# A hybrid decoder trunk: state columns, square sums and the order of work in the mixer

### Which function is being tuned?

```python
def mlstm_chunkwise(q, k, v, i_pre, f_pre):
    ...
    q = chunks(q)
    k = chunks(k) * (Dh ** -0.5)
    v = chunks(v)
    log_i = chunks(i_pre)
    log_f = jax.nn.log_sigmoid(chunks(f_pre))
    b = jnp.cumsum(log_f, axis=-1)
    g = b[..., -1]

    a = g[..., None] - b + log_i
    m_loc = jnp.max(a, axis=-1)
    w = jnp.exp(a - m_loc[..., None])
    C_loc = jnp.einsum('bhcl,bhcld,bhcle->bhcde', w, k, v)
    n_loc = jnp.einsum('bhcl,bhcld->bhcd', w, k)
    ...
    _, (C_prev, n_prev, m_prev) = lax.scan(step, init, xs)
    ...
    d_log = b[..., :, None] - b[..., None, :] + log_i[..., None, :]
    d_log = jnp.where(causal, d_log, -jnp.inf)
    m_inter = b + m_prev[..., None]
    m_comb = jnp.maximum(m_inter, jnp.max(d_log, axis=-1))
    s_w = jnp.exp(d_log - m_comb[..., None]) * jnp.einsum('bhcld,bhcsd->bhcls', q, k)
    inter_scale = jnp.exp(m_inter - m_comb)
    num = (jnp.einsum('bhcls,bhcse->bhcle', s_w, v)
           + inter_scale[..., None] * jnp.einsum('bhcld,bhcde->bhcle', q, C_prev))
    den = jnp.sum(s_w, axis=-1) + inter_scale * jnp.einsum('bhcld,bhcd->bhcl', q, n_prev)
    h = num / jnp.maximum(jnp.abs(den), jnp.exp(-m_comb))[..., None]
    return jnp.moveaxis(h, 1, 3).reshape(B, S, H, Dh)

def hybrid_mixer(h, w_in, ml_b_if, ml_norm_g, rg_conv_w, rg_conv_b, rg_w_a, rg_b_a,
                 rg_w_x, rg_b_x, rg_lam, rg_norm_g, w_out):
    z = h @ w_in
    ...
    ht = mlstm_chunkwise(q.reshape(shp), k.reshape(shp), v.reshape(shp),
                         if_pre[..., :ML_HEADS], if_pre[..., ML_HEADS:])
    ht = _rms(ht) * ml_norm_g.astype(jnp.float32).reshape(ML_HEADS, ML_HEAD_DIM)
    y_ml = jax.nn.sigmoid(o.astype(jnp.float32)) * ht.reshape(B, S, ML_WIDTH)

    xc = causal_depthwise_conv(rx, rg_conv_w, rg_conv_b)
    hr = rg_lru(xc, rg_w_a, rg_b_a, rg_w_x, rg_b_x, rg_lam)
    y_rg = hr * jax.nn.gelu(rgate.astype(jnp.float32), approximate=True)
    y_rg = _rms(y_rg) * rg_norm_g.astype(jnp.float32)

    y = jnp.concatenate([y_ml, y_rg], axis=-1).astype(h.dtype)
    return y @ w_out

def reference(...):
    h = x
    for l in range(DEPTH):
        h = h + hybrid_mixer(rmsnorm(h, norm_mix_g[l]), w_in[l], ...)
        u = rmsnorm(h, norm_ffn_g[l])
        j = l // 2
        if l % 2 == 0:
            h = h + swiglu(u, ffn_w_gate[j], ffn_w_up[j], ffn_w_down[j])
        else:
            h = h + moe_swiglu(u, moe_w_router[j], moe_w_gate[j], moe_w_up[j], moe_w_down[j])
    return rmsnorm(h, norm_final_g)
```

### What does the change do?

- The values lie in rows of 129 columns for each head, the last one 1.0, set once by GpSimd. The state product (L1392) and the products of the queries with the state (L1404) are 129 columns wide and give the sum of the keys and its product with the queries as the last column; the eight separate one-column products (L1394, L1406) are gone. The state goes to banks 4 and 5, and its copy to SBUF stands behind the square root on ScalarE.
- The state product is issued behind projection unit 8, not ahead of it.
- The row of log input gates is spread over the partitions by eight transposes of a broadcast column, where VectorE built eight diagonal matrices and TensorE multiplied them by ones.
- The product of queries and keys starts with heads 0 and 1 as soon as the first half of the keys is copied out, and waits for the second half ahead of head 2.
- The squares of the recurrent rows are done by ScalarE, not GpSimd; VectorE adds the four blocks into one, and two one-column products replace eight.
- VectorE does the low part of the recurrent rows ahead of the low part of unit 13 and of the gain, and the product with the output gate ahead of the low parts of units 14 and 15. ScalarE copies the output gate's second half ahead of the high part of unit 14.

```diff
--- before.py
+++ after.py
@@ -122,7 +122,7 @@
         gain_row = sb("gain_row", [P, D])
         if_bias = sb("if_bias", [P, LAYERS, 2 * H])
-        arena = [sb(f"arena{i}", [P, 1024]) for i in range(4)]
+        arena = [sb(f"arena{i}", [P, 1024 if i != 2 else TT * H * (P + 1)]) for i in range(4)]
         x_pad = sb("x_pad", [P, KR, S + CONV_PAD])
         PROWS = LAYERS * (2 * KD + (TAPS + 5) * KR)
@@ -132,8 +132,8 @@
 
         with ExitStack() as tiles:
-            w_dec, kwc, decT, num_s, r_g, i_g = (tiles.enter_context(nc.sbuf_tensor(n, [P, 1024], F32))
-                                                 for n in ("w_dec", "kwc", "decT", "num_s", "r_g", "i_g"))
+            w_dec, decT, num_s, r_g, i_g, kwc = (tiles.enter_context(nc.sbuf_tensor(n, [P, 1024 + (H if n == "kwc" else 0)], F32))
+                                                 for n in ("w_dec", "decT", "num_s", "r_g", "i_g", "kwc"))
         with ExitStack() as output:
             yr = [output.enter_context(nc.sbuf_tensor(n, [P, 1024], F32R))[:, :].rearrange("p (k s) -> p k s", k=KR)
@@ -147,7 +147,10 @@
         num_s_half = lambda c: num_s[:, c * BANK:(c + 1) * BANK]
         kw_tok = kwc[:, 0:BANK].rearrange("p (h s) -> p h s", h=H)
-        c_st = kwc[:, BANK:2 * BANK].rearrange("p (h s) -> p h s", h=H)
+        c_st = kwc[:, BANK:BANK + H * (P + 1)]
+        v_heads = v_tok[:, :].rearrange("p (c h n) -> p c h n", c=TT, h=H)
+        pairs = lambda two: two.rearrange("p b (h n) -> p b h n", h=2)
+        num_pairs = lambda c: num_s_half(c).rearrange("p (b h n) -> p b h n", b=2, h=2)
         xc = xn[:, 0, :].rearrange("p (k s) -> p k s", k=KR)
         gate_g = xn[:, 1, :].rearrange("p (k s) -> p k s", k=KR)
...
@@ -177,7 +180,7 @@
         m_prev = cols(H)
         exp_in, exp_out = cols(4 * H), cols(4 * H)
-        den, n_st = cols(TT * H), cols(H)
+        den = cols(TT * H)
         qn = cols(H)
         hsq, hstd, hrstd = cols(TT * H), cols(TT * H), cols(TT * H)
...
...
@@ -438,6 +441,7 @@
             g.memset(eps_c, EPS)
             g.memset(zero8, 0.0)
+            g.memset(v_heads[:, :, :, P:], 1.0)
             g.memset(x_pad[:, :, 0:CONV_PAD], 0.0)
             pool_own.after(pool, g.memset(acausal[:, :], 0.0))
@@ -460,9 +464,6 @@
                 pool.wait_ge(gx_read, l + 1)
                 g.tensor_tensor(rv(i_g), rv(i_g), xc, ALU.mult).then_inc(ix_s, 1)
-
-                pool.wait_ge(y_s, l + 1)
-                g.tensor_tensor(r_g[:, :], i_g[:, :], i_g[:, :], ALU.mult).then_inc(ysq_s, 1)
                 if l == 0:
                     pool.wait_ge(gx_ps, 1)
@@ -590,7 +591,9 @@
                         ins = a.copy((qT, kT)[part - 1][:, second * BANK:(second + 1) * BANK], bank)
                     elif part == 3:
-                        ins = a.copy(by_tok(v_tok), tiles)
+                        for c in range(TT):
+                            ins = a.copy(v_heads[:, c, 2 * second:2 * second + 2, 0:P],
+                                         tiles[:, c, :].rearrange("p (h n) -> p h n", h=2))
                     elif part == 4:
                         ins = a.activation(gate_g[:, 2 * second:2 * second + 2, :], tiles, ACT.Gelu_apprx_tanh)
@@ -641,24 +644,24 @@
                     ins = a.copy(decT[:, c * BANK:(c + 1) * BANK], ps[:, 4 + c, :])
                 ins.then_inc(decT_s, 1)
-                act.wait_ge(c_ps, l + 1)
-                a.copy(c_st, ps[:, 3, :].rearrange("p (h s) -> p h s", h=H))
-                a.copy(n_st, ps[:, SM, 32:32 + H]).then_inc(c_s, 1)
 
                 act.wait_ge(sqrt_in, l + 1)
                 a.activation(kT[:, :], kT[:, :], ACT.Sqrt).then_inc(sqrt_out, 1)
+                act.wait_ge(c_ps, l + 1)
+                a.copy(c_st.rearrange("p (b n) -> p b n", b=2), ps[:, 4:6, 0:2 * (P + 1)]).then_inc(c_s, 1)
                 evac(8)
                 hi(base + 12)
...
                 act.wait_ge(hsq_s, l + 1)
                 a.activation(hstd, hsq, ACT.Sqrt, bias=eps_c, scale=1.0 / DH).then_inc(hstd_s, 1)
-                evac(10)
 
                 act.wait_ge(yrg_s, l + 1)
                 a.copy(yr[0], rv(kT)).then_inc(yr_hi, 1)
+                a.activation(r_g[:, :], i_g[:, :], ACT.Square).then_inc(ysq_s, 1)
+                evac(10)
+                evac(11)
                 hi(base + 14)
-                evac(11)
                 hi(base + 15)
 
@@ -891,9 +894,7 @@
                 dve.wait_ge(cum_ps, l + 1)
                 own(v.tensor_copy(b_cum, ps[:, SM, 16:16 + TT * H]))
-                own(v.tensor_tensor(c2(r_in), ig, c2(b_cum), ALU.subtract))
-                v.tensor_tensor(decT[:, :].rearrange("p (n s) -> p n s", s=P), bc(ident[:, :], 1, [P, TT * H, P]),
-                                bc(r_in, 2, [P, TT * H, P]), ALU.mult).then_inc(diag_s, 1)
+                v.tensor_tensor(c2(r_in), ig, c2(b_cum), ALU.subtract).then_inc(r_in_s, 1)
 
                 dve.wait_ge(proj_out, l * MIX_UNITS + 2)
@@ -918,6 +919,7 @@
 
                 own(v.tensor_scalar(m_run[:, 0:H], cmax[:, 0:H], 0.0, None, ALU.max))
+                dve.wait_ge(r_in_s, l + 1)
                 v.tensor_copy(sel_in[:, 0:H], m_run[:, 0:H])
                 v.tensor_copy(sel_in[:, H:2 * H], b_cum[:, 0:H]).then_inc(sel_s, 1)
@@ -964,8 +966,10 @@
                 dve.wait_ge(numer_ps, l + 1)
                 isc = exp_out[:, H:2 * H]
-                v.tensor_tensor(qn, ps[:, SM, 36:36 + H], isc, ALU.mult)
-                own(v.tensor_tensor(hv(num_s_half(1)), hv4(ps[:, 4, :]), bc(isc, 2, [P, H, P]), ALU.mult))
+                across = pairs(ps[:, 4:6, 0:2 * (P + 1)])
+                two = lambda t: t.rearrange("p (b h) -> p b h", b=2)
+                v.tensor_tensor(two(qn), across[:, :, :, P], two(isc), ALU.mult)
+                own(v.tensor_tensor(num_pairs(1), across[:, :, :, 0:P], bc(two(isc), 3, [P, 2, 2, P]), ALU.mult))
                 v.tensor_tensor(num_s_half(1), ps[:, 7, :], num_s_half(1), ALU.add)
                 own(v.tensor_tensor(den[:, H:2 * H], den[:, H:2 * H], qn, ALU.add))
@@ -975,7 +979,6 @@
                 own(v.tensor_tensor(decT[:, :], num_s[:, :], num_s[:, :], ALU.mult))
                 v.tensor_reduce(hsq, decT[:, :].rearrange("p (n s) -> p n s", s=P), AX.X, ALU.add).then_inc(hsq_s, 1)
-                lo(base + 13)
                 dve.wait_ge(proj_out, l * MIX_UNITS + 10)
                 v.tensor_tensor(rv(i_g), rv(kT), gate_g, ALU.mult).then_inc(y_s, 1)
@@ -987,14 +990,18 @@
                 own(v.tensor_tensor(num_s[:, :].rearrange("p (n s) -> p n s", s=P), num_s[:, :].rearrange("p (n s) -> p n s", s=P),
                                     bc(hrstd, 2, [P, TT * H, P]), ALU.mult))
+                dve.wait_ge(yr_hi, l + 1)
+                v.tensor_tensor(yr[1], rv(kT), yr[0].bitcast(F32), ALU.subtract).then_inc(yr_lo, 1)
+                lo(base + 13)
                 nv = num_s[:, :].rearrange("p (c n) -> p c n", c=TT)
                 own(v.tensor_tensor(nv, nv, bc(gain_row[:, l * ML:(l + 1) * ML], 1, [P, TT, ML]), ALU.mult))
-                dve.wait_ge(yr_hi, l + 1)
-                v.tensor_tensor(yr[1], rv(kT), yr[0].bitcast(F32), ALU.subtract).then_inc(yr_lo, 1)
+                dve.wait_ge(ysq_s, l + 1)
+                own(v.tensor_tensor(r_g[:, 0:2 * S], r_g[:, 0:2 * S], r_g[:, 2 * S:], ALU.add))
+                v.tensor_tensor(r_g[:, 0:S], r_g[:, 0:S], r_g[:, S:2 * S], ALU.add).then_inc(ysum_s, 1)
+                dve.wait_ge(proj_out, (l + 1) * MIX_UNITS)
+                v.tensor_tensor(num_s[:, :], num_s[:, :], sig_o[:, :], ALU.mult).then_inc(yml_s, 1)
                 lo(base + 14)
                 lo(base + 15)
-                dve.wait_ge(proj_out, (l + 1) * MIX_UNITS)
-                v.tensor_tensor(num_s[:, :], num_s[:, :], sig_o[:, :], ALU.mult).then_inc(yml_s, 1)
                 dve.wait_ge(rgstd_s, l + 1)
                 own(v.reciprocal(rstd_rg, std_rg))
@@ -1347,18 +1354,22 @@
                 unit(4)
 
-                pe.wait_ge(diag_s, l + 1)
+                pe.wait_ge(r_in_s, l + 1)
                 for c in range(TT):
-                    ins = T.matmul(ps[:, 4 + c, :], ones[:, :], decT[:, c * BANK:(c + 1) * BANK], start=True, stop=True)
+                    for h in range(H):
+                        n = c * H + h
+                        ins = T.transpose(ps[:, 4 + c, h * P:(h + 1) * P], r_in[:, n:n + 1].broadcast_to([P, P]), ident[:, :])
                 ins.then_inc(r_ps, 1)
                 unit(5)
                 pe.wait_ge(sel_s, l + 1)
                 T.matmul(ps[:, SM, 24:24 + 2 * H], last[:, :], sel_in, start=True, stop=True).then_inc(sel_ps, 1)
-                pe.wait_ge(proj_out, l * MIX_UNITS + 6)
+                pe.wait_ge(proj_out, l * MIX_UNITS + 5)
                 head = lambda t, h, c: t[:, h * S + c * P:h * S + (c + 1) * P]
                 col = lambda b, h: ps[:, b, h * P:(h + 1) * P]
-                for c in range(TT):
-                    for h in range(H):
+                for h in range(H):
```

(31 more changed lines are left out.)

### What did one profiled run look like?

How to read it: one execution, slowest core, us unless ns; L and a number is a source line. 1 busy time by engine, 2 the same in 40 slices (tenths; PEclk the granted TensorE clock), 3 DMA queues, 4 the chain that set the end, 5 groups by cost and what they waited for, 6 DMA issues and landing times.

```text
span 1438.8 us, 20474 instructions
## 1 busy us (share of the span) xinstructions
PE 1399.6 (97%) x7521; PEld 1205.7 (84%) x7521; DVE 1148.5 (80%) x936; ACT 950.8 (66%) x821; POOL 65.5 (5%) x80
## 2 busy tenths in 40 slices
PE   6998999999999999999999999999999999999997
PEld 6997999998998788888888888888888888888885
DVE  5876544446785888988988898898888898889887
ACT  5474433436564677877777777787777777777775
POOL 2021000000000020000000000000000000002000
PEclk9999999999999999999999999999999999999998
DMA  9644655556307889999999999999999999999992
GB/s 280 231 132 154 205 176 175 175 184 190 124 2 253 317 280 396 392 394 377 371 396 384 374 365 394 386 360 393 383 364 395 385 358 384 393 368 369 393 395 119
DMA packets 210232, 437.48 MB, mean 304 GB/s; under 512 B 10792, under 2 KB 58000, under 8 KB 210192
## 3 DMA queue, kind: packets, MB, share of 16 engines
q1 hardware_dynamic: 205776, 423.28, 81.1%
q0 software_dynamic: 4416, 13.65, 2.6%
HBM read 429.03 MB, written 7.87 MB: 304 GB/s over the span
## 4 chain that ended last, share of the span: by engine, by line
PE 89%; DVE 4%; ACT 4%; DMA 2%; issue 1%; SPq 0%; ACTq 0%; DVEq 0%
PE ps L1241 84%; DVE w_lo L799 2%; PE ps L1547 2%; ACT w_hi L528 1%; DMA raw<-in_moe_w_gate 1%; DMA raw<-in_w_in 1%; ACT xn L550 1%; PE ps L1503 0%; DVE num_s L988 0%; DVE xn L806 0%; PE ps L1362 0%; PE ps L1494 0%; PE ps L1400 0%; PE ps L1372 0%; PE ps L1352 0%
## 5 line engine op out<-in xcount | busy, mean ns | idle before, releaser
L799 DVE TENSOR_TENSOR w_lo<-raw,w_hi 128x2048 fp32r<-128x2048 f32 x398 | 910.3, 2291 | 153.7 <-ACT w_hi L528 152.7
L528 ACT CAST w_hi<-raw 128x2048 fp32r<-128x2048 f32 x398 | 760.9, 1915 | 211.4 <-PE ps L1241 201.9
L1241 PE MATMUL ps<-w_hi,u_hi 128*128 128x512 f32 (+1 forms) x1056 | 405.3, 384 | 3.7 <-DVE w_lo L799 2.6
L1241 PE MATMUL ps<-w_lo,u_hi 128*128 128x512 f32 (+1 forms) x1056 | 399.0, 378 | 0.0
L1241 PE MATMUL ps<-w_hi,u_lo 128*128 128x512 f32 (+1 forms) x1056 | 398.2, 377 | 0.0
L1241 PE MATMUL ps<-w_hi 128*128 128x512 f32 x1072 | 332.2, 391 | 0.0
L1241 PEld LDWEIGHTS ps<-w_hi,u_hi 128*128 128x128 f32 x1056 | 199.0, 188 | 41.8 <-DVE w_lo L799 6.2
L1241 PEld LDWEIGHTS ps<-w_hi 128*128 128x128 f32 x1072 | 199.6, 188 | 40.1
L1241 PEld LDWEIGHTS ps<-w_lo,u_hi 128*128 128x128 f32 x1056 | 198.9, 188 | 37.5
L1241 PEld LDWEIGHTS ps<-w_hi,u_lo 128*128 128x128 f32 x1056 | 199.2, 189 | 34.8
L1241 PE MATMUL ps<-w_lo,w_hi 128*128 128x512 f32 x536 | 209.0, 390 | 0.0
(11 more groups left out here) (278 smaller groups left out, 762.3 us busy)
## 6 DMA issues: line engine op xcount, KB each, us to landing
raw<-in_moe_w_up SPq DMA_DIRECT2D x112, 1024.0 KB, 8.1
raw<-in_moe_w_down SPq DMA_DIRECT2D x111, 1024.0 KB, 7.6
raw<-in_moe_w_gate SPq DMA_DIRECT2D x110, 1024.0 KB, 7.5
raw<-in_w_in SPq DMA_DIRECT2D x24, 1024.0 KB, 8.6
raw<-in_ffn_w_gate SPq DMA_DIRECT2D x11, 1024.0 KB, 5.5
raw<-in_ffn_w_up SPq DMA_DIRECT2D x11, 1024.0 KB, 5.7
raw<-in_ffn_w_down SPq DMA_DIRECT2D x11, 1024.0 KB, 4.9
raw<-in_w_out SPq DMA_DIRECT2D x8, 1024.0 KB, 4.9
```

What stands on the lines that cost most here:

```text
L528: a.copy(w_hi[pair(n)][:, :], raw[raw_of(n)][:, :]).then_inc(hi_done, 1)
L799: v.tensor_tensor(w_lo[pair(n)][:, :], raw[raw_of(n)][:, :], w_hi[pair(n)][:, :].bitcast(F32), ALU.subtract).then_inc(lo_done, 1)
L1241: ins = T.matmul(out_ap, lhsT, rhs, start=first and n == 0, stop=final and n == PASSES - 1)
```

### What were the times without the change?

| | before |
|---|---|
| time, median of 3 runs | 1439.89 us (1439.84 to 1442.02) |
| time of the profiled execution | 1440.38 us |
| its span | 1438.8 us |
| granted TensorE clock, mean | 0.995 |
| TensorE matmul busy | 1399.6 us, 97% |
| VectorE busy | 1148.5 us, 80% |
| ScalarE busy | 950.8 us, 66% |
| GpSimd busy | 65.5 us, 5% |
| share of TensorE in the chain that ended last | 89% |
| 800 to 1400 us (experts) | TensorE busy 599.64 us of 600, DMA 380 GB/s |
| 376 to 426 us (second mixer) | TensorE busy 47.66 us of 50, VectorE 37.24, ScalarE 35.04 |

### Did it help?

The kernel now needs 0.95% less time.

The changed kernel takes 1426.32 us, median of 4 runs (1423.60 to 1428.45), beside 1440.21 us for the kernel before (4 runs, one more than in the table above, 1439.84 to 1442.02). The ratio is 0.9905, 95% interval 0.9893 to 0.9916: 13.9 us faster, where 12.0 were forecast, and inside the stated range.

What follows compares the result with a forecast made beforehand. TensorE was taken to bound the kernel, its matmuls filling 97% of the span; 3.64 us of work and 2.35 of waits make 6.0 us a mixer, 12.0 for two, giving 1428.0 us, range 1424.5 to 1432.5.

Steps and rivals of the forecast that it cites:

- The small products: TensorE's work removed in each mixer: one-column products 1.58 us, log gates' spread 0.8, squares' products 1.26; 3.64 us a mixer.
- The waits: TensorE's waits removed in each mixer: keys' second half 0.55 us, values' second half 0.75, recurrent rows' low part 1.05; 2.35 us.
- the third wait: TensorE's 1.05 us wait for the recurrent rows' low part goes, as VectorE no longer puts a 2.3 us weight unit ahead.
- the sum: Over TensorE's list in the mixers: 3.64 us of work plus 2.35 of waits, 6.0 us a mixer, 12.0 for two.
- The feared late copy of the state: State's copy behind a square root waiting for VectorE: 8 us late in each mixer would end at 1444 us; slower: 0.02.
- The low part of the recurrent rows, forecast some 3 us ahead of TensorE: TensorE arrives about 4 us earlier; by VectorE's list order the rows should still be ready some 3 us ahead of it.

### Why was the prediction right in its sum, and where its steps were off?

The main cause of the gain: in the kernel before, TensorE set the pace of both mixers, and the change took 3.8 us of small products and 3.2 us of waits off its list in each. Measured from the start of projection units 1 and 2 to the first residual add, a mixer took 102.7 us before and 95.7 us after, 13.87 us for the two, where the medians went from 1440.21 to 1426.32 us. The rest of the kernel passed the gain on whole: from the second mixer's add to ScalarE's last copy of an expert's output it is 976.8 us before and 976.6 us after.

- **The small products, forecast 3.64 us a mixer: right.** The prediction took products' recorded durations as the gain, 1.58 us for the one-column products, 0.8 for the log gates and 1.26 for the squares. The spread of the log gates went from 1.72 to 0.87 us, the square sums from 1.68 to 0.34 us, and 1.58 us of one-column products vanished into a 129th column, 3.77 us in all. With all these products put back and every order kept, each mixer was 3.96 us longer (1433.15 us in all), so none of that work had been hidden. A one-column product is nearly as dear as a wide one: 0.20 us each for N = 1 (0.79 us for four), 0.22 us for N = 129 (0.89 us for four).
- **The waits, forecast 2.35 us a mixer: this term was mis-sized.** The prediction took the idle time as recorded: 0.55 us for the keys' second half, 0.75 for the values' second half, 1.05 for the low part of the recurrent rows. Read from the sections of the two traces, the three waits were worth 0.70, 1.10 and 1.40 us, 3.20 in all; this makes 1.7 of the 1.9 us by which the forecast was short. With the product of queries and keys waiting for both halves of the keys and the state product ahead of unit 8 again, the waits recorded were 1.45 us a mixer and the price 1.82 us (1429.58 us in all): the state products took 1.13 us behind a wait and 0.89 us without one. The Trainium skill, TensorE: Matmul & The Clock Gate, "Step-by-step: what each phase is for", says that the drain of a product overlaps the fill of the next and that an isolated product can't hide its own; the slower products behind a wait agree with it, though no run here shows that this is their cause.
- **The reason given for the third wait was half of it in the kernel before.** The prediction said that the low part of the recurrent rows came late because a 2.3 us weight unit stood ahead of it on VectorE. But GpSimd's squares beside VectorE also stretched one multiply from 1.23 to 2.69 us. In the kernel before the wait took both together: with the squares alone moved to ScalarE, and the weight unit still ahead of the rows, it was gone (1434.39 us, of which the squares' six fewer products are a part), and with the order alone changed, and GpSimd still squaring, it was gone as well (1436.70 us). The changed kernel reaches that point 4.2 us earlier within the mixer (unit 9 begins 57.66 us into the stretch, and 61.90 before), and there the weight unit and the gain ahead of the rows are enough to make TensorE wait: with the order undone, TensorE waits 1.25 us and a mixer is 1.54 us longer. So the order that the prediction counted on is needed in the changed kernel. Whether it would do there with the squares back on GpSimd was not run; an estimate from the durations (the rows 1.46 us later than 409.77 us, unit 12 at about 411.8) says yes.
- **A move that the sum left out was needed for the gain.** The prediction put nothing down for it. In the changed kernel VectorE does the product with the output gate ahead of the low parts of units 14 and 15. In the kernel before TensorE never waited for that product, so no recorded wait pointed to it. Put back late in the changed kernel, it costs 2.38 us in the first mixer and 2.73 us in the second (1430.35 us): TensorE waits 2.2 us for the gated rows, and in the second mixer the loads of the experts' weights wait for them too, whose unit stands in VectorE's list ahead of the residual adds. In the kernel before that side chain had only 1.3 us of slack, by VectorE's wait for TensorE's last product (waits of VectorE, 420 to 450 us):

```profile
DVE resid L837 <- PE ps L1241: 1.3, 1, 1.3
```

- **The feared late copy of the state: did not come.** As its way to end slower the prediction named the state's copy, which stands behind a square root that waits for VectorE, 8 us late in each mixer. In the second mixer the square root ended at 391.31 us and the state product at 392.07; the copy began at 392.11 and ended at 392.70, 1.16 us before TensorE wanted it at 393.86.
- **The low part of the recurrent rows, forecast some 3 us ahead of TensorE, was 2 us ahead.** It was ready at 409.77 us in the second mixer. The recurrent rows' square sums began at 417.62 us behind unit 12's 24 products, which take 5.84 us, so unit 12 began at about 411.8.

Taken back one at a time, the four parts (the small products, TensorE's order, and VectorE's order in its two places) cost 3.96, 1.81, 1.54 and 2.38 us in the first mixer, 9.7 us, more than the 6.92 us that the whole change gave. They overlap: the two orders on VectorE partly guard against waits that the kernel before did not have, or had only in part, and that arise because TensorE comes earlier. ScalarE's own new order, the output gate copied ahead of the high part of unit 14, was not undone by itself. An estimate from the changed kernel's trace gives it little: the high part (1.9 us), put back between the two copies of the output gate, would end the second copy at about 413.6 us, and VectorE began the product with the gate at 414.21.

### What carries over to other kernels?

Where one engine sets the pace, the sum of durations and waits taken off its list is a fair forecast (here 12.0 us for 13.9); price a wait at somewhat more than its recorded idle time (here 1.82 us for 1.45). Then walk the engines that feed it with the new, earlier arrival times: side chains with small slack, a load among them, become the end, and an order that shows no wait in the old trace can be worth as much as a wait that does. Judge such parts by a fixed stretch of the trace: this one repeated to 0.02 us in the two mixers of most kernels, while whole times spread over 2 to 5 us.

### What was not expected of the hardware?

- GpSimd's square (2.94 us, 418.81 to 421.75) and VectorE's multiply of two SBUF operands (2.69 us, 420.14 to 422.83) overlap, and the multiply ended 1.08 us after the square did; in the kernel before with VectorE's order alone changed it ended 1.09 us after it (416.25, 417.34). Without the square beside it, it takes 1.23 us. So it looks blocked until GpSimd is done, rather than slowed throughout. VectorE's multiply just ahead (L982, 418.76 us), which also reads two SBUF operands and began 0.05 us before the square, took its usual 1.23 us. GpSimd's spans in a profile are rough, so the order of those two starts is not certain. The Trainium skill, SBUF — State Buffer, "SBUF: two separate sides", calls the port pair of the two engines an exclusive lock, which a VectorE instruction with two SBUF inputs needs against a GpSimd instruction that reads SBUF, and which the one that starts first keeps for the whole instruction. These durations agree.
- TensorE's granted clock from 15 to 30 us was 0.77 in the profiles of three of the eight kernels and 0.89 in the other five, kernels built from the one before and from the changed one among both. In that stretch TensorE waits for the first weights (3.6 us in the profile before, 3.3 after, for the low part of unit 0): part of that stretch was at the level of 1.2 GHz, part at 2.4. The row of 48 products with unit 0 took 8.57 us in the profile before and 7.50 after, and the last two groups of products of the kernel, which scatter the experts' outputs to the tokens (L1509 and L1510 before), 0.79 and 0.44 us before (granted clock 0.50, the 1.2 GHz level, behind a wait for the last rows), 0.49 and 0.24 after (1.00). That is 1.07 + 0.50 us. The first weights landed 0.2 us later in the profile after, so 0.8 + 0.5 us of the two spans' difference come from it, and no part of the change touches either place. The windows view of the two kernels, 15 to 30 us, before and after (the granted clock is the third figure from the end):

```profile
15.00:30.00 15.00, 11.42 (x74) 11.07 (x72) 10.75 (x9) 8.16 (x6) 0.00 (x0) 0.77 1.10 349
```

```profile
15.00:30.00 15.00, 11.73 (x84) 11.38 (x84) 10.46 (x9) 8.98 (x7) 0.00 (x0) 0.89 1.10 349
```
